# Query scaling of a dilated attention: contiguous reads and strided bf16 writes in place of strided reads and contiguous writes

## What was changed

Before, the operation for dilations 4 and 16 walks the tile residue by residue: it reads the projection (float32 in PSUM) and the inverse roots (float32 in SBUF) with a stride of 4 or 16 elements, 16 or 64 bytes, and writes bf16 in runs. After, it walks the tile token by token: both reads are contiguous, and neighbouring results go 128 elements (256 bytes) apart. The number of operations, their sizes, their waits and the place of every result are the same.

```diff
@@ -772,8 +772,8 @@
                     if d == 1 or c0 == 2048:
                         to, fr, rs = qz[pr, s, hh, c0:c0 + n], src[pr, 0:n], r[pr, 0:n]
                     else:
-                        to = qz[pr, s, hh, c0:c0 + n].rearrange("p (r u) -> p r u", r=d) if d == 4 else qz[pr, s, hh, 0:2048].rearrange("p (r u) -> p r u", r=d)[:, :, c0 // d:(c0 + n) // d]
-                        fr, rs = src[pr, 0:n].rearrange("p (u r) -> p r u", r=d), r[pr, 0:n].rearrange("p (u r) -> p r u", r=d)
+                        to = qz[pr, s, hh, c0:c0 + n].rearrange("p (r u) -> p u r", r=d) if d == 4 else qz[pr, s, hh, 0:2048].rearrange("p (r u) -> p u r", r=d)[:, c0 // d:(c0 + n) // d, :]
+                        fr, rs = src[pr, 0:n].rearrange("p (u r) -> p u r", r=d), r[pr, 0:n].rearrange("p (u r) -> p u r", r=d)
                     i = e.e.scalar_tensor_tensor(out=to, in0=fr, scalar=gain[pr, :], in1=rs, op0=ALU.mult, op1=ALU.mult)
                 if c0 + n == NC:
                     a = NT - c0
```

## What the kernel has to compute

```python
A_GROUPS = ((128, 1), (512, 4), (2048, 16))

def qkv_dilated(h, w_in, q_gain, k_gain):
    N, T, _ = h.shape
    qkv = jnp.einsum('ntd,dc->ntc', h, w_in).reshape(N, T, N_GROUPS_A, 3, H_A, HEAD_DIM)
    q = rms_norm(qkv[:, :, :, 0], q_gain[:, None, :])
    k = rms_norm(qkv[:, :, :, 1], k_gain[:, None, :])
    return q, k, qkv[:, :, :, 2]

def dilated_group_prompt(q, k, v, dil, n_steps, slopes):
    B, S, H, hd = q.shape
    Ls = S // dil
    def split(a):
        return a.reshape(B, Ls, dil, H, hd).transpose(0, 2, 1, 3, 4).reshape(B * dil, Ls, H, hd)
    o, lse = banded_window_attention(split(q), split(k), split(v), dil, n_steps, slopes, None)
...
```

## Baseline

| | |
|---|---|
| median of 3 runs | 3341.8 us (3338.53, 3341.8, 3416.58) |
| profiled execution, its own time | 3372.78 us |
| span of its slowest core (core 5) | 3371.2 us (8 cores: 3263.5 to 3371.2) |
| PE (TensorE) busy | 2726.6 us, 81% of the span |
| ACT (ScalarE) busy | 1461.2 us, 43% |
| DVE (VectorE) busy | 1422.2 us, 42% |
| L777, the query scaling of both attentions | 256.9 us busy in 320 operations |

### Its profile

One profiled execution on the slowest core, in us unless ns is written; L12 is line 12 of the kernel. 1 busy time (PEld: TensorE's weight loads), 2 busy tenths in 40 slices (PEclk: granted clock), 3 DMA queues, 4 the chain that ended last, 5 costly groups with the idle time before them and its releaser, 6 DMA issues.

```text
span 3371.2 us, 68312 instructions; the slowest of 8 cores (3263.5 to 3371.2 us)
## 1 busy us (share of the span) xinstructions
PE 2726.6 (81%) x25168; PEld 1805.1 (54%) x25168; DVE 1422.2 (42%) x2766; ACT 1461.2 (43%) x2735; POOL 538.9 (16%) x628
## 2 busy tenths in 40 slices
PE   3688888888888888469999986666478588899998
PEld 0365556564655655234444433333247567777776
DVE  4566666666766666242222225545332311111111
ACT  4557676757667575131101114868312122222222
POOL 0200000000000000001111101000000244445553
PEclk6899999999999999779999997787676699999999
DMA  6545544444535452636576544400342364555553
GB/s 218 81 82 90 98 79 91 85 77 85 105 74 92 81 91 60 169 61 90 75 103 90 75 65 77 78 20 17 75 160 103 120 188 105 145 151 151 151 151 51
DMA packets 218753, 333.85 MB, mean 99 GB/s; under 512 B 121632, under 2 KB 170912, under 8 KB 207424
## 3 DMA queue, kind: packets, MB, share of 16 engines
q0 software_dynamic: 141280, 249.44, 39.5%
q1 hardware_dynamic: 77152, 80.05, 7.7%
HBM read 681.20 MB, written 134.14 MB: 242 GB/s over the span
## 4 chain that ended last, share of the span: by engine, by line
PE 62%; ACT 14%; DVE 9%; issue 8%; DMA 6%; POOL 0%; ACTq 0%; DVEq 0%; SPq 0%; POOLq 0%
PE t_ps L1549 12%; PE t_ps L1111 10%; PE t_ps L589 9%; PE t_ps L605 7%; PE t_ps L1562 5%; PE t_ps L1123 4%; PE t_ps L1010 3%; DVE a_qz_u L777 3%; ACT a_sd_u L694 3%; PE t_ps L232 2%; ACT a_sd_u L696 2%; ACT a_et_u L718 2%; DVE a_acc_u L898 2%; DMA kp<-a_kf_u 1%; PE t_ps L1268 1%
## 5 line engine op out<-in xcount | busy, mean ns | idle before, releaser
L589 PE MATMUL t_ps<-t_R,a_w_u 128*128 128x512 bf16 (+2 forms) x2240 | 507.4, 372 | 110.5 <-DVE a_qz_u L777 87.9
L589 PEld LDWEIGHTS t_ps<-t_R,a_w_u 128*128 128x128 bf16 x2240 | 206.8, 100 | 336.0 <-issue 180.4
L1617 DVE TENSOR_TENSOR t_R<-t_R,t_ps 128x256 bf16<-128x256 f32 x240 | 93.5, 399 | 610.0 <-ACT t_R L1588 598.8
L718 ACT ACTIVATE a_et_u<-t_ps 128x512 bf16<-128x512 f32 x536 | 308.6, 588 | 96.2 <-PE t_ps L621 90.3
L1111 PE MATMUL t_ps<-f_h_u,f_wgu_u 128*128 128x512 bf16 (+1 forms) x1760 | 330.8, 351 | 7.7 <-ACT f_sd_u L223 3.9
L605 PE MATMUL t_ps<-a_w_u,t_R 128*128 128x128 bf16 x4608 | 301.5, 224 | 40.1 <-DVE a_sm_u L795 17.6
L777 DVE SCALAR_TENSOR_TENSOR a_qz_u<-t_ps,t_pvec,a_sd_u 64x512 bf16<-64x512 f32 (+2 forms) x320 | 256.9, 803 | 143.7 <-ACT a_sd_u L696 140.1
L605 PEld LDWEIGHTS t_ps<-a_w_u,t_R 128*128 128x128 bf16 x4608 | 288.3, 125 | 52.0 <-issue 51.4
L1549 PE MATMUL t_ps<-t_R,e_wa_u 128*128 128x128 bf16 x3696 | 231.2, 224 | 37.1 <-issue 36.8
L1111 PEld LDWEIGHTS t_ps<-f_h_u,f_wgu_u 128*128 128x128 bf16 x1760 | 160.8, 98 | 177.8 <-issue 14.1
L688 ACT ACTIVATE a_sq_u<-t_ps 128x512 bf16<-128x512 f32 (+3 forms) x330 | 178.3, 540 | 162.6 <-PE t_ps L589 160.0
(11 more groups left out here) (212 smaller groups left out, 4135.9 us busy)
## 6 DMA issues: line engine op xcount, KB each, us to landing
t_w_moe_b<-w_moe POOLq DMA_DIRECT2D x96, 704.0 KB, 8.6
a_w_u<-w_in_a POOLq DMA_DIRECT2D x72, 256.0 KB, 6.7
p_xt_u<-xin SPq DMA_DIRECT2D x8, 2048.0 KB, 9.3
a_kc_u<-cak POOLq DMA_DIRECT2D x24, 512.0 KB, 10.4
a_vc_u<-cav POOLq DMA_DIRECT2D x24, 512.0 KB, 12.7
f_wgu_u<-w_gu_dense POOLq DMA_DIRECT2D x44, 256.0 KB, 6.2
e_wa_u<-t_w_moe_b POOLq DMA_DIRECT2D x6, 1408.0 KB, 22.4
t_OTd<-a_acc_u SPq DMA_DIRECT2D x128, 64.0 KB, 2.1
```

What stands on the lines that cost most here:

```text
L589: i = e.e.matmul(RB[rn % 3][:, 0:n], lhsT=w[:, s, j, k, :], rhs=hsrc[:, k, col0 + c0:col0 + c0 + n], start=(k == 0), stop=(k == KC - 1))
L718: e.e.activation(out=et[:, un % 3], in_=SB[un % 2][:, :].rearrange("p (b h x) -> p b h x", b=2, h=2), func=AF.Exp, scale=0.125).then_inc(* ...
```

## Forecast, written ahead of the run

In the first attention TensorE, ScalarE and VectorE hand over in turn, none busy throughout. Of 44 us less VectorE time, 39% on the path gives 17 us, so 3325 us was expected, between 3304 and 3346 us.

## Timing with the edit

Slower: a run takes 5.8% more time than it did.

The kernel became slower. By the first comparison it takes 1.058 times the time of before (95% interval 1.039 to 1.077), with a median of 3557.5 us for four runs. In some runs the cores of one die, or the whole kernel, take over 1 to 1.5% longer; such runs are left out of every quotient and mean, and of this kernel those left lie at 3503.6 to 3551.5 us. A second comparison on another occasion gave 1.0446 (1.0358 to 1.0534). The profiled execution has a span of 3502.0 us on its slowest core (core 1), against 3371.2 us before.

The account below looks back on a forecast made before the run.

Parts of the forecast that it names:

- the strided reads cost 0.36 and 0.32 us an operation, 44 us in all: Query scaling on VectorE, dilations 4 and 16: excess over plain order at dilation 1, 44 us gone if strided writes are free.
- writes overlap the reads or cost little: Query scaling on VectorE: strided writes seem to add little beside reads; if they cost as much alone, nothing changes.
- the accumulation of the heads' outputs: VectorE operation reading and writing float32 strided: 1.18 us against 0.69 us plain, the indirect evidence that writes cost little.
- The compared line: The float32 accumulation on VectorE, its excess of 0.4 to 0.5 us for strided reads and writes together.
- The way to the other side: Query scaling: scattered 2-byte writes at 1.5 us an operation add 20 us, for 3362 us; slower by over 2%: chance 0.01.
- The share of the scaling's time that counts, 39%: Query scaling, first attention: about 101 of 257 us busy lie on the path, so 17 of 44 us are gained.
- the chain of waits: Profile's path through the engines before the change; the query scaling has 3% of it, about 101 us.
- The bound "even all 44 us is 1.3%": Whole kernel: the full 44 us saved would be only 1.3%, so faster by over 2% got chance 0.01.

## Afterwards

### Why the prediction was wrong

The main cause of the outcome: a bf16 result written to a place 256 bytes from its neighbour makes the scaling of 512 columns take 2.50 us, where the strided reads before had made it 1.08 to 1.12 us. 128 such operations add 179 us to VectorE, in a step for which TensorE waits, and the first attention, taken to end where the first output projection starts, ends at 1533 us in place of 1392 us. A kernel that kept the order of before and was merely given other work of the same length (2.55 us a half tile) ended this stage at 1545 us and, run beside the change, took 3495.4 us against 3482.5 us. So the length of the operation is enough for the whole loss; no cost of scattered writes to other engines showed.

Step by step:

- That the strided reads cost 0.36 and 0.32 us an operation, 44 us in all, was right: with all tiles scaled in order, without the reordering, the query scaling was busy 43.5 us less (213.4 us in place of 256.9). Only the read in SBUF costs (1.10 us against 0.74 us with 16 bytes between elements); the strided read in PSUM stayed at 0.74 us. The Trainium skill, "SBUF — State Buffer", section "Specifications (TRN2)", tells of lines of 16 bytes and a penalty where each access meets another line. By that rule the trace agrees for float32: 8 bytes apart is free at 0.74 us, 16 bytes apart isn't.
- That writes overlap the reads or cost little is the step that failed. It was taken from the accumulation of the heads' outputs, which writes float32 (1.18 us against 0.69 us for a plain product). For float32 it holds: strided reads and strided writes in one operation took 1.11 us, no more than one of them. For results of 2 bytes it doesn't: 1.35 us at 8 bytes and 2.36 to 2.49 us from 16 bytes on, at dilation 4 and 16 alike. The compared line differed in the type of its result (and in operation and width), and it carried the forecast; with operation, width and distance of 256 bytes kept the same, the type alone takes 1.08 us to 2.48 us. The Trainium skill, "Vector Engine (DVE) Microarchitecture Reference", section 5.2, gives 1.71 ns per column for 4-byte results that jump 4 KiB at every element, against 1.05 ns in order, 0.66 ns more. The float32 writes 256 bytes apart agree with that, 0.34 us over the 0.74 us of plain order being 0.66 ns a column more. The bf16 writes measured here cost 3.4 ns a column more.
- The way to the other side, 2-byte writes that cost more than the reads, was named, but sized at 1.5 us an operation and 20 us in all, with a chance of 0.01 for a loss over 2%. It was 2.50 us and 141 us.
- The share of the scaling's time that counts, 39%, taken from its part in the chain of waits before the change, was too low in both directions. 1.4 us more an operation, 179 us, came through as 141 us (79%); 43.5 us less came through as 25 us (58%). That chain counts what the line holds now. When the operation grew, VectorE's waits for ScalarE ahead of it took up 34 us (93.0 us before, 59.1 us after), and the rest was on the path. When it shrank, TensorE's waits for it fell by 28.5 us (87.9 to 59.4), but its waits for ScalarE at the sums of squares rose by 14 us (28.4 to 42.2).
- The clock was left out. Behind an idle time of 4.50 us eight matmuls took 3.57 us in place of 1.89 us; around the queries of dilation 16 the granted clock fell from 0.94 to 0.68. The projections took 29 us more of TensorE's time, beside 115 us more of waiting. In the kernel that kept the order and was only made longer, the mean matmul went from 372 to the same 388 ns, so this doesn't need scattered writes. It isn't in proportion to the waiting either: with dilation 4 alone changed, TensorE waited 70 us more and the mean matmul took 373 ns.
- The bound "even all 44 us is 1.3%" was a bound of the gain alone. No row bounded the loss. It was priced at 20 us, for 3362 us, and the range of 3304 to 3346 us ended below even that.

What stays open: the first comparison gave 1.058, the second 1.0446, and the delay of the stage is 141 us of 3342 us, 1.042. The two intervals overlap from 1.039 to 1.053. The stage of the experts, at the end, took 613 to 694 us on the cores before and 614 to 683 us after, medians of 644 and 641 us, and the slowest core is decided there, so the rest is most likely scatter of that stage. The kernel that was only made longer scattered as much: it ended its first attention at 1545 and 1544 us on the two occasions and took 3464.5 and 3495.4 us in the mean. No run isolated the scatter. Why a 2-byte write costs this much isn't shown either, only from which distance on; nor why the projections' matmuls slowed with both dilations changed and hardly with one.

### What to carry to other kernels

When a reordering has to be strided on one side, look at the bytes of an element on that side: here 512 float32 elements 16 bytes apart cost VectorE 0.36 to 0.38 us, read from SBUF or written to it, and 512 such bf16 results 1.74 us; strided bf16 reads weren't measured. Put the stride on a PSUM operand if possible, which cost nothing here, and keep 2-byte results in runs. Where no row shows the very form that a change brings in (engine, memory, type and stride of the result), the range must be open on that side; and where engines wait for each other in turn, a share read from the chain of before holds for neither direction: here 79% of the added time came through, with both dilations changed and with one (70 of 88 us), and 58% of the saved.

### What the runs showed of the hardware that was not expected

- VectorE, scaling of 64x512 (64 partitions, 512 columns), one float32 input in PSUM and one in SBUF, contiguous reads. bf16 results 2, 4, 8, 16 and 256 bytes apart: 0.74, 0.78, 1.35, 2.48 and 2.48 us. Float32 results 4, 8, 16 and 256 bytes apart: 0.74, 0.74, 1.12 and 1.08 us.
- All 128 partitions in one such operation took 2.49 us, as long as 64.
- Reading PSUM with 16 bytes between elements cost VectorE nothing (0.743 us), reading SBUF so 0.36 us.
